# Moving the split input u from residue 128 to residue 96 (mod 256) in SBUF, in a two-block transformer kernel

**Trace summary.** One profiled execution on the slowest core, in us unless ns is written; L12 is line 12 of the kernel. 1 busy time (PEld: TensorE's weight loads), 2 busy tenths in 40 slices (PEclk: granted clock), 3 DMA queues, 4 the chain that ended last, 5 costly groups with the idle time before them and its releaser, 6 DMA issues.

```text
span 2274.7 us, 38707 instructions
## 1 busy us (share of the span) xinstructions
PE 2136.0 (94%) x16399; PEld 2025.7 (89%) x16399; DVE 1443.9 (63%) x1828; ACT 962.9 (42%) x1091; POOL 175.0 (8%) x153
## 2 busy tenths in 40 slices
PE   5899999999979899999999999999998898899887
PEld 4899999987749899999999899999997698899767
DVE  3546777779788947777545644557745445775543
ACT  2433433334325634334334434454444345434532
POOL 1000000000010000000000000004300000330000
PEclk9999999999989799999999899999998889999878
DMA  9688678833223357886655355545343034443401
GB/s 323 241 277 276 223 266 294 280 98 120 81 93 130 112 180 245 290 295 212 214 187 181 97 187 173 184 130 167 114 114 128 12 119 148 136 126 112 130 1 56
DMA packets 270793, 383.86 MB, mean 169 GB/s; under 512 B 8441, under 2 KB 230727, under 8 KB 270679
## 3 DMA queue, kind: packets, MB, share of 16 engines
q1 hardware_dynamic: 246983, 293.59, 40.0%
q0 software_dynamic: 22288, 85.02, 10.6%
q10 hardware_dynamic: 1408, 3.59, 0.4%
HBM read 381.06 MB, written 1.11 MB: 168 GB/s over the span
## 4 chain that ended last, share of the span: by engine, by line
PE 81%; DVE 12%; ACT 4%; issue 3%; DMA 0%; SPq 0%; DVEq 0%; ACTq 0%
PE bank L643 21%; PE bank L644 21%; PE bank L645 21%; PE bank L1090 3%; DVE w_hl L1773 3%; PE bank L669 2%; ACT w_hl L1328 1%; PE bank L704 1%; DVE e_long L2175 1%; DVE conv_acc L2101 1%; PE bank L1137 1%; PE bank L689 1%; PE bank L716 1%; DVE e_long L2152 1%; PE bank L1127 1%
## 5 line engine op out<-in xcount | busy, mean ns | idle before, releaser
L1773 DVE TENSOR_TENSOR w_hl<-raw,w_hl 128x2048 fp32r<-128x2048 f32 (+1 forms) x281 | 642.4, 2287 | 435.8 <-ACT w_hl L1328 435.5
L1328 ACT ACTIVATE w_hl<-raw 128x2048 fp32r<-128x2048 f32 (+1 forms) x281 | 532.2, 1894 | 223.6 <-PE bank L645 219.1
L643 PE MATMUL bank<-u_hl,w_hl 128*128 128x256 f32 x2080 | 596.7, 287 | 0.0
L644 PE MATMUL bank<-u_hl,w_hl 128*128 128x256 f32 x2080 | 592.3, 285 | 0.0
L645 PE MATMUL bank<-u_hl,w_hl 128*128 128x256 f32 x2080 | 592.0, 285 | 0.0
L643 PEld LDWEIGHTS bank<-u_hl,w_hl 128*128 128x128 f32 x2080 | 403.0, 194 | 10.1 <-issue 8.4
L644 PEld LDWEIGHTS bank<-u_hl,w_hl 128*128 128x128 f32 x2080 | 403.1, 194 | 0.0
L645 PEld LDWEIGHTS bank<-u_hl,w_hl 128*128 128x128 f32 x2080 | 402.8, 194 | 0.0
L643 PE MATMUL bank<-h_hi,w_hl 128*128 128x256 f32 x800 | 226.9, 284 | 3.8 <-DVE h_lo L1870 3.8
L644 PE MATMUL bank<-h_lo,w_hl 128*128 128x256 f32 x800 | 225.8, 282 | 0.0
L645 PE MATMUL bank<-h_hi,w_hl 128*128 128x256 f32 x800 | 225.7, 282 | 0.0
(11 more groups left out here) (396 smaller groups left out, 4096.0 us busy)
## 6 DMA issues: line engine op xcount, KB each, us to landing
ada<-in_ada_w POOLq DMA_DIRECT2D x72, 1024.0 KB, 6.8
raw<-in_w_in SPq DMA_DIRECT2D x60, 1024.0 KB, 5.3
raw<-in_ffn_w_gate SPq DMA_DIRECT2D x55, 1024.0 KB, 7.3
raw<-in_ffn_w_up SPq DMA_DIRECT2D x55, 1024.0 KB, 5.3
raw<-in_ffn_w_down SPq DMA_DIRECT2D x55, 1024.0 KB, 5.1
raw<-in_ssd_w_in SPq DMA_DIRECT2D x20, 1024.0 KB, 5.3
raw<-in_w_out SPq DMA_DIRECT2D x16, 1024.0 KB, 5.1
raw<-in_ssd_w_out SPq DMA_DIRECT2D x8, 1024.0 KB, 5.1
```

The lines of the kernel that those rows point to most:

```text
L643: pe.matmul(out_, wh, xh, start=start, stop=False, skip_group_check=True)
L644: pe.matmul(out_, wh, xl, start=False, stop=False, skip_group_check=True)
L1328: nc.scalar.activation(whi[slot][:, 0:n], raw[slot][:, 0:n], ACT.Copy).then_inc(S["hi_done"], 1)
L1773: ve.tensor_tensor(wlo[slot][:, 0:n], raw[slot][:, 0:n], whi[slot][:, 0:n].bitcast(F32), ALU.subtract)\
```

**Old kernel.**

- median, three runs: 2274.41 us
- profiled execution, own time: 2276.35 us
- its span: 2274.7 us
- TensorE matmul busy: 2136.0 us (94%)
- TensorE weight load busy: 2025.7 us (89%)
- VectorE busy: 1443.9 us (63%)
- ScalarE busy: 962.9 us (42%)
- share of TensorE in the chain that ended last: 81%
- mean granted TensorE clock: 0.94
- HBM traffic over the span: 168 GB/s

**Reference program.**

```python
def rmsnorm(x, g):
    xf = x.astype(jnp.float32)
    y = xf * lax.rsqrt(jnp.mean(xf * xf, axis=-1, keepdims=True) + EPS)
    return (y * g.astype(jnp.float32)).astype(x.dtype)

def modulate(x, g, shift, scale):
    return rmsnorm(x, g) * (1 + scale) + shift

def swiglu(u, wg, wu, wd):
    return (jax.nn.silu(u @ wg) * (u @ wu)) @ wd
...
        x = x + 0.5 * m[:, 2] * swiglu(modulate(x, norm_g[i, 0], m[:, 0], m[:, 1]),
                                       ffn_w_gate[i, 0], ffn_w_up[i, 0], ffn_w_down[i, 0])
...
        proj = h @ w_in[layer]
```

**Change tried.** It adds 224 bytes ahead of u_hl and 32 bytes behind it. The base 16512 and the tiles ahead of u_hl put it at 98432, which is 128 past a multiple of 256; with the change it stands at 98656, which is 96 past one. All fixed tiles behind it, and region, move by 256 bytes. By the sizes in the code region is 96 past a multiple of 256 before and after, and so are uc_hl, h_hi, h_lo and fin_lo, which lie at whole KiB from it. The three tiles that share u's address move with it, and the distance between the two parts of streams grows by 32 bytes.

```diff
         x = fixed("x", [P, KB, T])
+        top[0] += 224
         u_at = top[0]
         u_hl = fixed("u_hl", [P, 2, KB, T], F32R)
         u_hi, u_lo = u_hl[:, 0, :, :], u_hl[:, 1, :, :]
+        top[0] += 32
         scratch_at = top[0]
         scratch = fixed("scratch", [P, KB, T])
```

**Forecast.** TensorE was taken to bound the kernel: 11.1 us from moving reads of u, plus 1.7 us with u stationary, less 2 us of waits, about 11 us off 2274.4, so 2264 us, range 2257 to 2276.

**After the run.** About level: a run takes 0.38% less time than it did.

| | before | after |
|---|---|---|
| median | 2268.56 us (17 runs, 2264.5 to 2277.19) | 2262.49 us (17 runs, 2252.66 to 2263.75) |
| ratio of the runs | 1 | 0.9962, 95% interval 0.9949 to 0.9974 |
| profiled execution, own time | 2276.35 us | 2263.75 us |
| its span | 2274.7 us | 2262.1 us |
| mean granted TensorE clock | 0.94 | 0.943 |

The account below looks back on a forecast made before the run.

Parts of the forecast that it names:

- the order in which u is read or the distance of its two halves: Case for no change: the slow pace belongs to something else about u; time stays near 2274 us; within 0.5% given 0.50.
- TensorE bounds the kernel here, and the distance between starts is what counts: Product lines L643, L644, L645: 63% of the chain of waits, matmuls back to back, start-to-start distance counts, not shown duration.
- h and uc_hl show what residue 96 brings, so 6,528 x 1.7 ns = 11.1 us: Matmuls with u_hl moving: if residue is the cause, they go from 120.0 ns to h's 118.3 ns, saving 11.1 us.
- Matmuls that hold u stationary may add 1.7 us: Some 1,000 matmuls with u as stationary operand: an estimated further 1.7 us saved at the same 1.7 ns each.
- a way to a slower kernel: Residue 96 costs stationary u or 512-column reads 10 ns on some 1,500 matmuls, moving reads gain nothing: about 2290 us; slower 0.06.
- Waits on VectorE and ScalarE eat 2 us: Where attention work is mixed in, waits on these engines eat an estimated 2 us of the gain.
- About 11 us off 2274.4: Whole kernel: the net saving after all terms, taken from a start of 2274.4 us, with 2264 us predicted.

**Why the prediction was right in its main step and where it missed.**

The change moved the split input u from 128 to 96 bytes past a multiple of 256 in SBUF, and the kernel took 0.9962 of its time before (interval 0.9949 to 0.9974), 8.6 us less. The main cause is that u no longer shares its residue modulo 256 with the weight tile w_hl, which lies at 128. TensorE alternates a weight load from w_hl with a 256-column read of u, and the mean distance between two such matmuls went from 119.8 to 118.3 ns (120.0 to 118.3 in one stretch without waits); over 6,528 of them the timeline holds 11.0 us less (812.7 to 801.7 us), of which about 9.3 us is this distance itself and the rest lies in steps of 160 ns and more. That it is the pair and not u's own residue, nor the order in which u is read or the distance of its two halves, is shown by moving w_hl alone to residue 96: u, with its residue and layout kept, sped up to 117.5 ns (798.8 us), and the matmuls on the hidden activations h, which stay at residue 96, slowed down from 118.4 to 119.9 ns (287.3 to 289.9 us). With w_hl and u both at 96 the products on u and on h ran at 120.0 ns and the kernel took 1.003 of its time before. Moving u and all behind it by a whole 256 bytes left the pace at 119.8 ns and the time at 0.9999.

- "TensorE bounds the kernel here, and the distance between starts is what counts": right. The other engines' sums moved by at most 1 us, and the kernels rank by time as they rank by the sum of u's distances: 0.9938 with 798.8 us, 0.9962 with 801.7, 0.9986 with 807.2 (u at residue 0), 0.9999 with 812.3, 1.0030 with 814.8.
- "h and uc_hl show what residue 96 brings, so 6,528 x 1.7 ns = 11.1 us": near in size: 11.0 us in the sum, 9.3 us without the steps of 160 ns and more, since over the whole kernel the distance fell by 1.5 ns and not by the 1.7 of the two stretches compared. As a reason it was incomplete: h was fast because its residue differs from that of w_hl, which the prediction did not think of. In this change the two readings give the same number; in the kernel with both tiles at 96 they differ, and reading the residue alone would have forecast a gain where there was a loss of 0.3%.
- "Matmuls that hold u stationary may add 1.7 us": their pace did gain, and more than that, from 119.9 to 117.0 ns, and in the state-space stage from 119.7 to 116.9 ns, some 2.6 us over about 890 steps. So the effect is there whichever of the two tiles is held. But nothing of it arrived: with longer steps counted the sums went from 99.6 to 99.4 us and from 56.5 to 57.1 us. The steps of 160 ns and more grew by 2.8 us in each of the two groups, in part because more of them stood at half the granted clock (61 and 19 before, 69 and 28 after).
- What the sum left out: the 504 matmuls of 512 columns that read u and the context's uc_hl together. The prediction named such a loss only as a way to a slower kernel. They went from 229.2 to 233.2 ns, 4 ns each and not the 10 ns of that case, 2.4 us more in sum. 11.0 less and 2.4 more is 8.6 us less, the measured middle; that it meets so exactly is luck, as the sums also hold steps at half the clock.
- "Waits on VectorE and ScalarE eat 2 us", an estimate: TensorE's idle time (span less busy) went from 138.7 to 140.3 us, 1.6 us more, in one profiled execution of each. In the control that moved u by a whole 256 bytes and left its pace alone it was 132.5 us, so a difference of this size says nothing, and whether waits ate any of the gain is not shown.
- "About 11 us off 2274.4": the start of the subtraction was the median of three runs. Over 17 runs it is 2268.6 us, and over 29 later ones 2268.8. By the medians the start was 5.8 us too high and the saving 4.9 us too large (11 where 6.1 was measured; by the ratio of the runs it was 8.6). The two errors nearly cancelled and led to 2264, 1.5 us from the measured 2262.5. That the time came out so close is partly luck.

The Trainium skill, "TensorE: Matmul & The Clock Gate", section "Part 2: What happens when you issue a matmul", says that TensorE has two independent SBUF read ports and that loading the next tile's weights takes no read bandwidth from the running matmul. The traces agree that the two overlap nearly fully, as 188 ns of weight load and 281 ns of matmul pass every 118 ns; but one is not without effect on the other here, since the pace changes by 1.1 to 2.3 ns, and the median weight load by 4 ns, with where one tile lies relative to the other.

What stays open: why two equal residues cost anything; why u at 0 with w_hl at 128 gives 118.7 ns, u at 96 with w_hl at 128 gives 118.3 ns and u at 128 with w_hl at 96 gives 117.5 ns; and why 512-column reads go the other way, slow where the residues differ (233 ns) and quickest where all three are equal (227 ns). No run took these apart. A period of 256 bytes fits u and h in all six kernels (a step of 256 changed nothing, a difference of 128 did), but no other differences were tried. The rule is also not one of each matmul by itself. The output products of the two attention layers read a high part that stands at u's address and a low part at residue 96. In the kernel before, the high part shares w_hl's residue and feeds two matmuls of three, and yet the 768 of them run at 118.7 ns; these two starts are 48 matmuls apart, 118.5 ns each:

```profile
2230.80 0.28 PE L644 MATMUL bank<-fin_lo,w_hl 128*128 128x256 f32 x1
...
2236.49 0.28 PE L644 MATMUL bank<-fin_lo,w_hl 128*128 128x256 f32 x1
```

With w_hl at 96, where the low part shares its residue and the high part does not, they run at 117.8 ns, and only with all three at 96 at 120.0 ns. So the full slow pace was seen only where the high part, the low part and w_hl all had one residue.

**What to carry to other kernels.**

Where TensorE runs back to back and each matmul has its own weight load, look at the residues modulo 256 of the two tiles it reads, as a pair: here unequal residues were worth 1 to 2% of each 256-column matmul, at no instruction's cost. Moving w_hl away from u did at least as much as moving u away from w_hl, 0.9938 against 0.9962 of the time before (the intervals, 0.9917 to 0.9959 and 0.9949 to 0.9974, overlap), although w_hl then shared its residue with h. A residue for w_hl that none of its partners has was not tried. Read the distance between starts in a stretch without waits and at one granted clock, not the shown duration, and compare two tiles within one stage; that told 1.7 ns apart, where single runs of one kernel lie up to 12.7 us apart and the whole effect is 8.6 us. Check each width by itself, since the 512-column reads moved the other way.

**What the runs showed that was not expected.**

The kernel before ranges from 2264.5 to 2277.2 us, more than the effect under study, and the two profiled executions at u's old pace show where some of that lies. The profiled execution of before has a span of 2274.7 us, that of the kernel with all 256 bytes ahead of u, where u keeps residue 128, 2262.9 us, though their u matmuls take 812.7 and 812.3 us. In the stretch of the second attention layer where probabilities are multiplied with the values, the windows (us, PE busy and count, granted clock, DMA share, GB/s) read, in before:

```profile
2190.00:2203.00 13.00, 9.34 (x41) 0.75 0.01 1
2203.00:2216.00 13.00, 13.00 (x74) 0.85 0.00 0
```

in after:

```profile
2178.00:2191.00 13.00, 9.33 (x40) 0.74 0.00 1
2191.00:2204.00 13.00, 13.00 (x77) 0.87 0.00 0
```

and with all 256 bytes ahead of u:

```profile
2181.00:2194.00 13.00, 9.16 (x46) 1.00 0.01 1
2194.00:2207.00 13.00, 13.00 (x97) 1.00 0.00 0
```

In the same code TensorE, busy some 9 of 13 us in all three, was granted part of the time 1.2 GHz in two executions and 2.4 GHz throughout in the third. Between the starts of the second stage's value products and of the output products behind them, that third execution gained 3.0 us on before (it led by 9.1 us at 2200.7 and by 12.1 us at 2208.8 on before's time axis). The change and its residues have no part in this, as the two slow stretches stand in before and after alike. It means that the difference of two single spans (12.6 us between before and after) is not the effect of the change, and that like matmuls within the trace are the better measure of it, their distances at the full granted clock above all.
